# Dummy TensorE products at the free points of the last two recurrent bodies

**Profile.** The page is one execution under the profiler, slowest core; times in us unless marked ns, Lnnn a source line. Parts: engine busy times, 40 slices in busy tenths (PEclk is TensorE's granted clock), DMA queues, the critical chain, the costliest instruction groups (busy, mean ns, idle before and its releaser), DMA issues.

```text
span 1060.0 us, 17363 instructions; the slowest of 8 cores (1052.1 to 1060.0 us)
## 1 busy us (share of the span) xinstructions
PE 1005.0 (95%) x7522; PEld 820.9 (77%) x7522; DVE 596.3 (56%) x652; ACT 509.3 (48%) x584; POOL 86.1 (8%) x99
## 2 busy tenths in 40 slices
PE   6999999999999989999998888999999999979997
PEld 5888888888888779778786766788777878767875
DVE  4333232323212274735356652689888888768885
ACT  5332222323121343553255433567776777666774
POOL 0000000000000130130131322010001000101000
PEclk9999999999999989999999898899999999999999
DMA  7323223232322234212224102869999999958993
GB/s 218 119 80 121 98 82 117 80 119 80 105 94 87 112 109 144 81 42 80 82 82 141 42 3 82 281 235 327 342 345 328 333 343 345 326 175 292 330 339 135
DMA packets 28091, 182.16 MB, mean 172 GB/s; under 512 B 4151, under 2 KB 4935, under 8 KB 6894
## 3 DMA queue, kind: packets, MB, share of 16 engines
q1 hardware_dynamic: 28014, 181.04, 49.8%
HBM read 179.17 MB, written 1.86 MB: 171 GB/s over the span
## 4 chain that ended last, share of the span: by engine, by line
PE 78%; DVE 8%; DMA 5%; ACT 5%; issue 3%; POOL 1%; SPq 0%; DVEq 0%; ACTq 0%; POOLq 0%
PE ps L497 64%; DVE w_lo L473 4%; DMA raw<-in_panels 4%; ACT w_hi L459 2%; PE ps L1758 1%; DMA act_memory<-in_panels 1%; PE ps L507 1%; PE ps L1740 1%; PE ps L1749 1%; PE ps L762 1%; PE ps L2321 1%; PE ps L510 1%; PE ps L1767 0%; PE ps L1341 0%; PE ps L638 0%
## 5 line engine op out<-in xcount | busy, mean ns | idle before, releaser
L473 DVE TENSOR_TENSOR w_lo<-raw,w_hi 128x2048 fp32r<-128x2048 f32 x85 | 194.2, 2289 | 128.4 <-ACT w_hi L459 128.4
L459 ACT ACTIVATE w_hi<-raw 128x2048 fp32r<-128x2048 f32 x86 | 164.0, 1913 | 191.8 <-PE ps L497 188.5
L497 PE MATMUL ps<-act_hi,w_hi 128*128 128x512 f32 (+2 forms) x504 | 190.3, 378 | 4.5 <-DVE act_lo L652 4.5
L497 PE MATMUL ps<-act_lo,w_hi 128*128 128x512 f32 (+2 forms) x504 | 188.2, 373 | 0.0
L497 PE MATMUL ps<-act_hi,w_lo 128*128 128x512 f32 (+2 forms) x504 | 188.1, 373 | 0.0
L473 DVE TENSOR_TENSOR w_lo<-act_memory,w_hi 128x2048 fp32r<-128x2048 f32 x56 | 126.9, 2288 | 18.6 <-ACT w_hi L459 18.6
L497 PEld LDWEIGHTS ps<-act_hi,w_hi 128*128 128x128 f32 x504 | 96.9, 192 | 21.8 <-issue 5.6
L497 PE MATMUL ps<-w_hi,m_hi 128*128 128x512 f32 x272 | 110.5, 406 | 1.6 <-DVE w_lo L473 1.4
L497 PEld LDWEIGHTS ps<-act_lo,w_hi 128*128 128x128 f32 x504 | 96.9, 192 | 16.7 <-issue 0.7
L497 PEld LDWEIGHTS ps<-act_hi,w_lo 128*128 128x128 f32 x504 | 96.7, 192 | 16.4
L459 ACT ACTIVATE w_hi<-act_memory 128x2048 fp32r<-128x2048 f32 x56 | 105.9, 1914 | 4.0 <-DMA act_memory<-in_panels 3.9
(11 more groups left out here) (347 smaller groups left out, 1490.1 us busy)
## 6 DMA issues: line engine op xcount, KB each, us to landing
raw<-in_panels SPq DMA_DIRECT2D x87, 1024.0 KB, 6.3
act_memory<-in_panels SPq DMA_DIRECT2D x56, 1024.0 KB, 10.8
x<-in_panels SPq DMA_DIRECT2D x18, 1024.0 KB, 11.3
x<-in_x SPq DMA_DIRECT2D x4, 512.0 KB, 8.5
k_cache<-in_k_cache SPq DMA_DIRECT2D x2, 1024.0 KB, 5.9
v_cache<-in_v_cache SPq DMA_DIRECT2D x2, 1024.0 KB, 8.4
consts<-in_consts SPq DMA_DIRECT2D x1, 928.0 KB, 7.2
g_post<-in_norm_g SPq DMA_DIRECT2D x1, 512.0 KB, 12.8
```

The costliest lines, as they stand in the source:

```text
L459: act.activation(hi[slot][:, :], raw_slots[raw_slot(i)], ACT.Copy).then_inc(s_hi, 1)
L473: dve.tensor_tensor(lo[slot][:, :], raw_slots[raw_slot(i)], hi[slot][:, :].bitcast(F32), ALU.subtract).then_inc(s_lo, 1)
L497: mm = pe.matmul(out, left[a], right[b], start=(first and n == 0), stop=(last and n == 2))
```

**Old kernel.**

- time, median of 3 runs: 1063.89 us (1061.73 to 1064.56)
- the profiled execution's own time: 1061.9 us
- span of the slowest core in it (core 0): 1060.0 us
- spans of the eight cores: 1052.1 to 1060.0 us
- mean granted TensorE clock of the cores: 0.979 to 0.989
- TensorE busy on core 0: 1005.0 us (95%)
- VectorE, ScalarE, GpSimd busy: 596.3, 509.3, 86.1 us
- chain that ended last: TensorE 78%, VectorE 8%, DMA 5%, ScalarE 5%

**Task.**

```python
def rwkv7_scan(s0, r, w, k, v, a_, b_):
    def step(s, inp):
        r_t, w_t, k_t, v_t, a_t, b_t = inp
        sa = jnp.einsum('bhij,bhj->bhi', s, a_t)
        s = s * w_t[:, :, None, :] + sa[..., :, None] * b_t[:, :, None, :] + v_t[..., :, None] * k_t[:, :, None, :]
        return s, jnp.einsum('bhij,bhj->bhi', s, r_t)
    ...

def even_mixer(h, w_in, ..., w_out, past):
    proj = h @ w_in
    ...
    o_fox = fox_prompt(q, k, v, logf)          # or fox_sample, with the cache
    ...
    s_fin, y = rwkv7_scan(s0, r_h, rh(decay), k_mod, v_h, -kk, kk * rh(a))
    ...
    y = (y + bonus.reshape(bsz, t_len, RW_WIDTH)) * g
    mixed = jnp.concatenate([o_fox.reshape(bsz, t_len, FOX_WIDTH), y.astype(h.dtype)], axis=-1)
    out = mixed @ w_out
```

**Patch.** At a point of bodies 2 and 3 that the plan leaves free, TensorE now issues `WARM[at]` products of 256 columns, with `at` the point's number in its body. They multiply the identity with constants and write to PSUM bank 3, columns 0 to 255; nothing reads what they write. Each group first waits until the last real content of these columns has been read. `POINTS` is 16 and `TT` is 4, so the points are 32 to 63. The points of that range which the plan names for TensorE are 34, 37, 40, 42, 44, 46, 48, 50, 52, 54, 55, 57, 58 and 61.

```diff
 POINTS = 16
+WARM = (0, 2, 0, 2, 0, 2, 0, 2, 0, 2, 0, 2, 1, 0, 0, 0)
...
+    def pe_warm(pe, X, at):
+        if at in (1, 3, 5, 7, 9):
+            lv = at // 2 + 1 + (at > 1)
+            pe.wait_ge(s_rwd, V[f"qn{lv - 1}" if lv > 2 else "q_unit", X])
+        elif at in (11, 12):
+            pe.wait_ge(s_rwa, A["W", X])
+        for _ in range(WARM[at]):
+            pe.matmul(ps[:, 3, 0:256], ident[:, :], cst["tri_ones"][:, 0:256], start=True, stop=True)
+
     def pe_beside(pe, point):
+        if point not in PLAN["pe"] and 2 * POINTS <= point < POINTS * TT:
+            pe_warm(pe, *divmod(point, POINTS))
         for what, *n in PLAN["pe"].get(point, ()):
```

**Outcome.** The edit hardly moved the run time (+0.36%).

The kernel with the dummies took 1068.97 us (median of 17 runs, 1064.61 us the lowest) against 1064.56 us for the kernel before in 17 runs beside it. The ratio is 1.0036, with a 95% interval from 1.0021 to 1.0051: slower by 0.36%, or 3.8 us (4.4 us between the two medians). (Runs in which one die ran at a lower clock are left out of all ratios and means.)

The account below looks back on a forecast made before the run. The prediction took TensorE's in-order chain to bound the last two bodies: +6.2 us of unhidden dummies less 4.2 us of returned clock gives +2.0 us, thus 1066 us, 8 times in 10 between 1059.5 and 1071.5.

Parts of the forecast that it names:

- within 0.3%: Case that the changed kernel's time stays within 0.3% of the kernel before; chance 0.37.
- slower: Case that the changed kernel is slower by more than 0.3%; chance 0.38.
- The price of a dummy: TensorE, last two bodies: 256 columns take about 0.53 us, twice that at the low clock; 19 make 10.1 us.
- The queue time, 6.2 us: TensorE's chain in the last two bodies: dummies with no pause to fill add about 6.2 us.
- Which dummies are hidden: Three pairs behind 0.81 us pauses, one behind 1.43 us, one with 0.4 us to spare: about 3.9 us hidden.
- The clock that returns, 4.2 us: Core 0, 580 to 660 us: half of the 8.4 us clock deficit comes back, 4.2 us.
- The other side, 1059 us: Full clock through both bodies, next dip averted: 8.4 us or somewhat more return against 6.2; faster had chance 0.25.
- the places without dummies: Pause before the lora products, stream attention: no dummy or one behind them, so only half the deficit was taken back.

**Why the prediction was right about the cost and wrong about what comes back.**

The main cause, outright: the 19 dummies lengthen TensorE's way through the last two bodies by some 5 to 6 us, nearly all of it by the eleven that stand outside the pauses of 0.81 and 1.43 us, and the clock that they save returns only 2.7 us on the mean of the cores. On cores that held the full clock throughout, that part took 78.3 us with the eight dummies in these pauses alone and 82.9 us with all 19. The time went from 1064.56 to 1068.97 us, ratio 1.0036 (1.0021 to 1.0051).

The prediction was a sum: +6.2 us of queue time (what the dummies add to TensorE's chain), -4.2 us of clock, thus +2.0 us and 1066 us in a range of 1059.5 to 1071.5. The time fell inside the range. The forecast difference of 2.0 us is about half of the measured one, which is 4.4 us between the medians, 3.8 us by the ratio, and 6.1 us on the slowest core in a repetition beside the kernel before on one chip. The prediction gave "within 0.3%" and "slower" almost the same chance, and the measured 0.36% lies at the border between them.

- **The price of a dummy.** It was put at 0.53 us from a product of 512 columns. The pair behind the lora products takes 1.06 us to the next product at the full clock, thus 0.53 us each; 2.01 us for the pair at the low clock. Right.
- **The queue time, 6.2 us.** With the change run again beside the kernel before, the mean core was 3.6 us longer with 7.1 us less time at the low clock. At 0.38 us of span for 1 us at the low clock, which the scatter of the cores gives, the queue had grown by 6.2 us (standard error 0.6). Read from cores at the full clock it is 5.2 us, against an estimate of 77.7 us for the kernel before. The size is right within these two.
- **Which dummies are hidden.** It was reckoned that the four pairs behind pauses of 0.81 and 1.43 us, and 0.4 us of another, are hidden, and that the first pair of a body isn't. With only those four pairs, the queue grew by 0.6 us and the ratio was 0.9983 (0.9959 to 1.0007). With four other pairs, as many dummies, it grew by 3.9 us, and the ratio was 1.0050 (1.0038 to 1.0063), on another chip and against the kernel before there. The way through the two bodies took 82.1 us on the mean core with the first eight and 85.7 us with the others, against 82.0 us before. That is the strongest sign of what the loss is made of. Two single entries were wrong, and it was luck that they went opposite ways: the pause of 0.41 us lies ahead of the product behind which the pair stands, so it hides nothing, and that pair pushes the next product by 1.21 us; the pair at the first point of body 2 costs 0.14 us and not 1.06 us at the full clock, because a pause of 0.75 us follows one product later. The prediction had read this place from a core that went through it at the low clock, where that pause doesn't exist.
- **The clock that returns, 4.2 us: the step that failed.** It was taken as half of the clock deficit of 8.4 us that one core had between 580 and 660 us. A deficit was counted as if each us of it were a us of the span. The runs give 0.38 us of span per us at the low clock, thus 0.76 us per us of deficit. The pause of 0.75 us above shows one reason: at the low clock it closes, so part of what the clock loses is taken from waits. The time at the low clock fell by 7.1 us on the mean core, which is a deficit of 3.6 us, near the 4.2 that was assumed, and worth 2.7 us. Most of it came back behind the two bodies (393.1 us to the end before, 390.8 us with the change), and not in them, from which the 4.2 us had been reckoned. The half itself was a guess, so the sum landed as near as it did partly by luck.
- **The slowest core.** The time is the slowest core's, and the prediction made no difference between it and the mean. In the repetition the slowest core of each execution was 8.4 us above the mean core, against 5.8 us before: 2.6 us more (standard error 1.0), which with the 3.6 us of the mean core makes up the 6.1 us but for rounding. It had 46.9 us at the low clock against 49.2 us before, 2.3 us less with a standard error of 4.2 us, so whether it gets less clock back than the mean isn't shown.
- **Why the saving is partial.** Where the dummies filled a pause, the low stretch behind it went: with the pairs in pauses alone, the stretch behind the 1.43 us pause is at the full clock, with TensorE busy 3.44 us of the 4 us ahead of it, where it is at 0.57 in the kernel with the pauses open (busy 2.42 us of 4). But the pauses of 1.89 us ahead of the lora products and of 1.15 us inside the state update get no dummy, and stay. Of the change's first profile, core 3 still ran at 0.74 from 580 to 600 us and at 0.78 from 640 to 660 us. That the places without dummies would keep their low stretches was said in the prediction, and held.
- **The other side, 1059 us,** should have come true if the clock stayed full through both bodies. Single cores do that: core 1 of the repetition held 1.00 from 580 to 680 us and ended at 1051.5 us. But in the same execution core 0 had 0.91, 0.88 and 0.82 in the same instructions and ended at 1065.8 us. And even core 1 needed 82.9 us for the two bodies, against 82.0 us of the mean core before: in them a full clock would have returned no more than the 4.3 us between 82.0 and the estimated 77.7 us, less than the dummies cost.

The Trainium skill, "TensorE: Matmul & The Clock Gate", in the section "A second HAM failure mode: psum-queue depth-cycling", tells of a kernel in which TensorE's short idle spells between groups of products make its clock go back and forth. The trace agrees: between 577 and 668 us of core 0 before, no pause was longer than 2.17 us, and by 660 us its clock had fallen three times (granted clock 0.50 from 586 to 590 us, 0.66 from 620 to 624 us, 0.50 from 656 to 660 us). The same page of the Trainium skill, in "What's actually happening", lists two states of the gate, 1.2 and 2.4 GHz; the stretches that lie wholly inside a low spell show 0.50 here, as the one from 664 to 668 us on core 1 before, and the values between are stretches that hold some of both.

What stays open is why the slowest core is further from the mean. The distance was 7.7 us (standard error 0.6) in the change's first 16 executions and 8.4 us (1.0) in the repetition, against 6.0 (0.5) and 5.8 us (0.2) for the kernel before; but it was not wider with the pause pairs alone (5.6) or with twice the dummies (5.4). Three things could widen it, and none is shown to. A moved low stretch that meets the dummies themselves, as on core 3 where a pair took 2.01 us, makes the two effects add on one core. A us at the low clock goes with more span with the change (0.43 us in its first executions and 0.39 in the repetition, against 0.36 and 0.34 before). And the stop in the stream attention, of 1.91 us on the slowest core of the first profile and 1.71 us on that of the repetition, is absent before; but it is also there with the pause pairs alone, where the distance isn't wider.

**What to carry to other kernels.**

A product that keeps TensorE's clock up was free here only where a pause was at least as long as it: take the pauses one by one from the timeline (their length, what ends them, and on which side of the free point they lie), from a core that has the full clock there, and put nothing where the next real product starts at once and no pause follows soon. Reckon what the clock gives back by the low time that goes, times what the scatter of the cores says it is worth (0.38 here, not 0.5), and remember that the time is the slowest core's, not the mean's. Where the clock scatters from core to core, compare the spans and clocks of all cores over many executions before reading two profiles line by line.

**What was not expected of the hardware.**

- One execution treats eight cores with the same stream of instructions very differently: between 580 and 680 us, in the repetition of the change, core 1 kept the clock at 1.00, and core 0 had 0.91, 0.88 and 0.82; they ended 14.3 us apart.
- Three dummies (points 59 and 60 of the last body, 1.6 us of products) went with more clock than eight others. Without them the eight no-pause dummies left the time at the low clock where it was (36.3 us against 34.0 us before on the same chip); with them it was 8.2 us less than before (28.2 against 36.4 us, on the other chip), and between 660 and 680 us the mean core had 3.4 us of it instead of 7.4.
- An edit can bring a stop of TensorE of up to 2.0 us at a place that it doesn't touch (the value products of the stream attention), for which the profile shows no wait: on six and on eight of eight cores with the change, on none before, on none with twice the dummies.
